# A conditioned hybrid decoder layer on 8 cores: w_ada staged in fp32 through three rotating buffers, w_in loaded by row blocks

## The chip, the cores and the metric

One Trainium2 chip, 8 cores, each running the same program on its own half of a sequence (4096 tokens and 32 tokens of halo). There is no exchange between cores. The metric is the device time of the slowest core in microseconds.

## What is computed

The reference, cut to what matters (D_MODEL 1024, batch 4, sequence 8192, w_ada 1024x3072, w_in 1024x2560):

```python
mod = jax.nn.silu(c) @ w_ada + b_ada
shift, scale, gate = jnp.split(mod, 3, axis=-1)
h = layer_norm(x) * (1.0 + scale[:, None, :]) + shift[:, None, :]
proj = h @ w_in + b_in
u_a, z_a, glu_b, z_b = proj[..., :o1], proj[..., o1:o2], proj[..., o2:o3], proj[..., o3:]
pooled = causal_multiscale_pool(u_a)
y_a = jnp.einsum("bsgc,gcd->bsgd", pooled, w_pool) + b_pool
y_a = y_a.reshape(y_a.shape[0], y_a.shape[1], D_POOL) * ls_pool * jax.nn.silu(z_a)
v = glu_b[..., :D_CONV] * jax.nn.sigmoid(glu_b[..., D_CONV:])
v = causal_depthwise_conv(v, w_dw, b_dw)
v = jax.nn.silu(layer_norm(v) * ln_conv_g + ln_conv_b)
y_b = (v @ w_pw + b_pw) * jax.nn.silu(z_b)
y = jnp.concatenate([y_a, y_b], axis=-1) @ w_out + b_out
x = layer_norm(DEEPNORM_ALPHA * x + gate[:, None, :] * y) * ln_post_g + ln_post_b
```

All inputs are fp32 in HBM. The kernel multiplies in bf16.

## The kernel before

**Tiles.** Each core goes through 8 tiles of 512 tokens. A tile is normalised (`LN1`), transposed on PE (`TR`), projected by w_in in 20 groups of 128 columns (`ip_group`, L737: 8 matmuls of 128x512 into one PSUM bank), pooled (`POOLING`, on POOL and DVE), convolved (`CV`: 21 taps as diagonal matmuls on PE, L849, and 10 taps on DVE, L855), normalised again (`ST`), projected by w_pw (`PW`), and by w_out with the final layer norm (`OPF`). The back half of tile k-1 is interleaved with the front half of tile k. Projection groups m0 to m3 are u_a, m4 to m7 z_a, m8 to m15 the GLU pair, m16 to m19 z_b. In the first tile the same groups are also run for the 32 halo tokens (128x32 matmuls from `hTh`).

**Preamble.** Before the first projection the modulation must be known. The activation silu(c) is spread into `rep`; `mm_mod` (L648) multiplies it with the 8 row blocks of w_ada, 6 matmuls of 128x512 for each, accumulating in PSUM banks pF0 to pF5, and `mm_modb` (L657) adds the bias. DVE extracts the diagonals (L687), reduces them to the columns `modcol` (L691, L694), forms `bprow` (L698, L699), and then scales the first tile's `hT` and `hTh` (`MODT`, L552, L556). The gate part of the modulation stays in banks pF4 and pF5 until DVE has multiplied all 8 row blocks of w_out by it (`fold`, L717 and L722). Banks are handed out in turn, so the 512-wide groups m0 and m1 use pF4 and pF5.

**Transfers.** x, its reloads for the residual and the stores go through SP's queue, and so do the small inputs. The weights go through POOL's queue and are cast from fp32 to bf16 on the way. w_ada's 8 row blocks go to 8 places that are free in the preamble: one in `win`, one in `ubuf`, two in `wout`, four in `arena`. w_in follows in five blocks of 512 columns, each over all 8 row blocks; then, once `modcol` is there, w_pool, w_out in 8 row blocks, w_pw and gpb. The buffer `win` holds w_ada block 0, so no w_in transfer is issued before the matmuls of that block have read it.

**Order.** The operations are recorded in program order with their reads and writes; `_schedule` then lists them engine by engine with estimated costs, the longest remaining path first. Semaphore waits follow from the dependences. `after_issue` keeps operations of one engine in a given order, and `after` is a plain dependence: the first two w_ada transfers wait for the first five x loads. Each engine runs its list in order, SP's transfers too.

```python
wa = [win[:].rearrange("p a b -> p (a b)")[:, 8 * DIN - WA:8 * DIN],
      ubuf[:].rearrange("p a b -> p (a b)").bitcast(BF16)[:, 0:WA],
      wout[:].rearrange("p a b -> p (a b)")[:, 0:WA],
      wout[:].rearrange("p a b -> p (a b)")[:, WA:2 * WA]] + [arena[:, i * WA:(i + 1) * WA] for i in range(4)]
```

## Time and profile before

| | |
|---|---|
| median of 3 runs | 858.39 us (856.91 to 858.75) |
| profiled execution, its own time | 858.93 us |
| its span on the slowest core (core 2) | 857.4 us |
| spans of the 8 cores | 850.9 to 857.4 us |
| busy share PE, DVE, ACT, POOL | 80%, 66%, 40%, 38% |
| mean granted clock of TensorE, core 2 | 0.919 |
| moved by DMA, core 2 | 66.61 MB, 22783 packets |

The span runs from the first to the last instruction of a core; the execution's own time is 1.5 us longer. Busy shares are averages over the whole span. The 40 slices of the page are 21.4 us each. The bytes and GB/s of a transfer that casts are counted at the size that is written (bf16), half of the fp32 size that is read. Names such as `arena<-w_ada` mean a transfer or operation that writes the first and reads the second; lines are those of the code above.

### The profile page before, as it was taken

How to read it: one execution, taken by the hardware profiler on the slowest of the kernel's cores; microseconds unless marked ns; L12 is line 12 of the kernel's file. 1: busy time of each engine (PE TensorE's matmuls, PEld its weight loads, DVE VectorE, ACT ScalarE, POOL GpSimd, SP SyncE). 2: the span in 40 equal slices, each digit the busy share in tenths (PEclk: the TensorE clock that was granted, in tenths of full speed). 3: DMA queues.
4: the chain of work that ended last, by engine and by line, in shares of the span. 5: the costliest groups of instructions: out<-in, count | busy, mean ns of one | idle time of the engine just before them, and what ended most of it. 6: DMA issues, size and time to landing. Idle time of an engine off the chain costs nothing.

```text
span 857.4 us, 10383 instructions; the slowest of 8 cores (850.9 to 857.4 us)
## 1 busy us (share of the span) xinstructions
PE 688.8 (80%) x3206; PEld 296.0 (35%) x3206; DVE 566.3 (66%) x1008; ACT 346.1 (40%) x443; POOL 328.0 (38%) x324
## 2 busy tenths in 40 slices
PE   0444236979998989889989898999988998999482
PEld 0212113434344434434443344434433443444130
DVE  5387052598459965997599759974885578640456
ACT  4320102149524832474248323842275236622311
POOL 2203004006261655165526542563346243634311
PEclk9965768989999999999999999899999999999886
DMA  7999970002013111321132112211201030112003
GB/s 172 193 195 210 159 146 0 1 26 74 1 58 124 67 49 50 122 76 49 50 105 93 50 49 99 98 51 50 99 25 49 28 121 1 50 50 99 24 25 123
DMA packets 22783, 66.61 MB, mean 78 GB/s; under 512 B 2468, under 2 KB 8228, under 8 KB 22600
## 3 DMA queue, kind: packets, MB, share of 16 engines
q1 hardware_dynamic: 14024, 50.61, 17.0%
q0 software_dynamic: 8704, 15.34, 11.5%
q8 instruction: 26, 0.43, 0.2%
q14 instruction: 29, 0.24, 0.1%
HBM read 63.45 MB, written 16.78 MB: 94 GB/s over the span
## 4 chain that ended last, share of the span: by engine, by line
PE 31%; DVE 23%; issue 14%; DMA 12%; POOL 12%; ACT 8%; DVEq 1%; POOLq 0%; SPq 0%; ACTq 0%
DVE pF L855 17%; PE pF L931 10%; PE pF L737 8%; PE pF L849 6%; DMA arena<-w_ada 5%; DMA wout<-w_out 4%; PE pF L905 3%; POOL scr L795 2%; POOL scr L800 2%; ACT arena L895 2%; PE pF L933 2%; POOL scr L805 1%; DMA fbuf<-x 1%; POOL fbuf L952 1%; POOL arena L892 1%
## 5 line engine op out<-in xcount | busy, mean ns | idle before, releaser
L737 PE MATMUL pF<-hT,win 128*128 128x512 bf16 x1280 | 304.6, 397 | 65.1 <-DVE wout L722 29.5
L855 DVE SCALAR_TENSOR_TENSOR pF<-vbuf,colt,pF 128x512 f32<-128x512 bf16 x280 | 199.7, 752 | 25.2 <-PE pF L849 10.0
L737 PEld LDWEIGHTS pF<-hT,win 128*128 128x128 bf16 x1280 | 126.8, 101 | 231.6 <-issue 101.0
L849 PE MATMUL pF<-vbuf,diag 128*128 128x512 bf16 x712 | 155.4, 379 | 0.0
L931 PE MATMUL pF<-wout,arena 128*128 128x512 bf16 x512 | 121.2, 380 | 1.0 <-DVE arena L909 1.0
L938 DVE SCALAR_TENSOR_TENSOR fbuf<-fbuf,pF 128x512 f32<-128x512 f32 x64 | 44.0, 687 | 90.2 <-PE pF L933 87.7
L849 PEld LDWEIGHTS pF<-vbuf,diag 128*128 128x128 bf16 x712 | 68.5, 97 | 84.8 <-issue 1.6
L795 POOL TENSOR_TENSOR scr<-ubuf 128x543 f32<-128x543 f32 x32 | 35.9, 1121 | 151.9 <-ACT ubuf L753 146.3
L578 ACT ACTIVATE hT<-pT,modcol 128x512 bf16<-128x512 bf16 x56 | 41.8, 776 | 91.5 <-PE pT L568 88.0
L948 ACT ACTIVATE fbuf<-fbuf,fnm,frs 128x1024 f32<-128x1024 f32 x32 | 39.7, 1240 | 96.3 <-DVE fnm L508 96.3
L496 POOL TENSOR_SCALAR fve<-fmv 128x1 f32<-128x1 f32 x32 | 8.0, 250 | 175.9 <-DVE fmv L945 169.7
L952 POOL TENSOR_TENSOR fbuf<-fbuf,gpbt 128x1024 f32<-128x1024 f32 x28 | 65.8, 2349 | 17.6 <-ACT fbuf L948 17.6
L955 POOL TENSOR_TENSOR fbuf<-fbuf,gpbt 128x1024 f32<-128x1024 f32 x28 | 67.3, 2404 | 4.3 <-POOL fbuf L952 0.4
L931 PEld LDWEIGHTS pF<-wout,arena 128*128 128x128 bf16 x512 | 47.6, 98 | 58.6 <-issue 6.9
L769 ACT ACTIVATE arena<-pF,colt 128x512 bf16<-128x512 f32 x32 | 21.8, 687 | 92.7 <-PE pF L737 92.7
L905 PE MATMUL pF<-arena,wpw 128*128 128x512 bf16 x128 | 35.9, 441 | 27.9 <-ACT arena L895 25.9
L814 DVE SCALAR_TENSOR_TENSOR arena<-scr,ubuf 128x512 bf16<-128x512 f32 x32 | 29.0, 908 | 36.4 <-POOL scr L810 21.2
L942 DVE BATCH_NORM_STATS2 fst<-fbuf 128x6 f32<-128x512 f32 x64 | 44.3, 692 | 5.2
L753 ACT ACTIVATE ubuf<-pF,colt 128x512 f32<-128x512 f32 x32 | 22.2, 694 | 44.4 <-PE pF L737 44.4
L539 ACT ACTIVATE xn<-xin,lnm,lrs 128x1024 bf16<-128x1024 f32 x30 | 35.8, 1238 | 4.3 <-DVE lnm L508 3.1
L785 DVE SCALAR_TENSOR_TENSOR vbuf<-pF,colt,arena 128x512 bf16<-128x512 f32 x32 | 23.3, 748 | 21.1 <-PE pF L737 16.1
L745 POOL COPY vbuf<-vbuf 128x128 bf16<-128x128 bf16 x7 | 4.0, 565 | 86.6 <-DVE pF L855 86.6
...
## 6 DMA issues: line engine op xcount, KB each, us to landing
...
wout<-w_out POOLq DMA_DIRECT2D x8, 256.0 KB, 34.1
...
```

The costliest lines, as they stand in the source:

```text
L578: P.op("act", lambda e, c=c, bank=bank: e.activation(out=hT[:, c, :], in_=bank[:, (c % 2) * 512:(c % 2 + 1) * 512], func=AF.Identity, bias ...
L737: ins = e.matmul(bank[:, 0:n], lhsT=win[:, kc, m * 128:(m + 1) * 128], rhs=src[:, kc, n0:n0 + n], start=(kc == 0), stop=(kc == 7))
L795: P.op("pool", lambda e, A=A, src=src: e.tensor_tensor(out=A[:, 1:W], in0=src[:, 1:W], in1=src[:, 0:W - 1], op=ALU.add), reads=[b_ubuf[g]] ...
L849: ins = e.matmul(bank[:], lhsT=diag[:, j, t, :], rhs=vbuf[:, j, HL - (KW - 1) + t:HL - (KW - 1) + t + TT], start=(t == 0), stop=(t == npe ...
L855: P.op("dve", lambda e, j=j, t=t, bank=bank: e.scalar_tensor_tensor(out=bank[:], in0=vbuf[:, j, HL - (KW - 1) + t:HL - (KW - 1) + t + TT], ...
L905: ins = e.matmul(bank[:], lhsT=wpw[:, ki, mo * 128:(mo + 1) * 128], rhs=lnv[:, ki, :], start=(ki == 0), stop=(ki == 3))
L931: e.matmul(bank[:], lhsT=lhs, rhs=wout[:, kc, h * 512:(h + 1) * 512], start=(kc == 0), stop=False)
L938: P.op("dve", lambda e, h=h, bank=bank, r=r: e.scalar_tensor_tensor(out=fbuf[r][:, h * 512:(h + 1) * 512], in0=fbuf[r][:, h * 512:(h + 1) ...
L942: P.op("dve", lambda e, h=h, r=r: e.bn_stats(out=fst[r][:, h, :], in_=fbuf[r][:, h * 512:(h + 1) * 512]), reads=[b_fbuf[r]], writes=[b_fst ...
L948: P.op("act", lambda e, r=r: e.activation(out=fbuf[r][:], in_=fbuf[r][:], func=AF.Identity, bias=fnm[r][:], scale=frs[r][:]), reads=[b_fbu ...
L952: P.op(aff_eng, lambda e, r=r: e.tensor_tensor(out=fbuf[r][:], in0=fbuf[r][:], in1=gpbt[:, 0:D], op=ALU.mult), reads=[b_fbuf[r], b_gpbt], ...
L955: P.op(aff_eng, lambda e, r=r: e.tensor_tensor(out=fbuf[r][:], in0=fbuf[r][:], in1=gpbt[:, D:2 * D], op=ALU.add), reads=[b_fbuf[r], b_gpbt ...
```

## The change

w_ada is no longer cast on the way. Its 8 row blocks are transferred as fp32 by SP into three staging buffers in turn (two in `arena`, one in `wout`), 12 KB for each partition. After each transfer one engine casts the block to bf16: DVE blocks 0, 3 and 6, ACT blocks 1, 4 and 7, POOL blocks 2 and 5. The bf16 blocks go to three places in turn (in `diag`, in `ubuf`, in `arena`), from which `mm_mod` reads. So block k is transferred when block k-3 has been cast, and cast when the matmuls of block k-3 are done. w_in stays on POOL's queue with its cast, in 8 row blocks of 128x2560 in place of 5 column blocks, no longer behind w_ada, and every projection group now waits for all 8 of them.

```diff
--- before.py
+++ after.py
@@ -402,7 +402,7 @@
         modcol = sb("modcol", [128, 24], F32); b_modcol = Buf("modcol")
         bmask = sb("bmask", [128, 4], F32); b_bmask = Buf("bmask")
 
-        win = sb("win", [128, 8, DIN], BF16); b_win = [Buf("win%d" % i) for i in range(5)]
+        win = sb("win", [128, 8, DIN], BF16); b_win = [Buf("win%d" % i) for i in range(8)]
         wout = sb("wout", [128, 8, D], BF16); b_wout = [Buf("wout%d" % i) for i in range(8)]
         wpw = sb("wpw", [128, 4, 512], BF16); b_wpw = Buf("wpw")
         wpool = sb("wpool", [128, 4, 128], BF16); b_wpool = Buf("wpool")
@@ -475,12 +475,13 @@
             return colt[:, c:c + n]
 
         WA = 3 * D
-        wa = [win[:].rearrange("p a b -> p (a b)")[:, 8 * DIN - WA:8 * DIN],
+        stg = [arena[:, 0:2 * WA].bitcast(F32), arena[:, 2 * WA:4 * WA].bitcast(F32),
+               wout[:].rearrange("p a b -> p (a b)")[:, 0:2 * WA].bitcast(F32)]
+        stg_bufs = [b_sza + b_szb + b_sig, b_pooled + b_cbf + b_csq, b_wout[0:6]]
+        wa = [diag[:].rearrange("p a b c -> p (a b c)")[:, 0:WA],
               ubuf[:].rearrange("p a b -> p (a b)").bitcast(BF16)[:, 0:WA],
-              wout[:].rearrange("p a b -> p (a b)")[:, 0:WA],
-              wout[:].rearrange("p a b -> p (a b)")[:, WA:2 * WA]] + [arena[:, i * WA:(i + 1) * WA] for i in range(4)]
-        wa_bufs = [list(b_win), b_ubuf, b_wout[0:3], b_wout[3:6],
-                   b_sza + b_szb[0:2], b_szb[2:4] + b_sig, b_pooled + b_cbf[0:2], b_cbf[2:4] + b_csq]
+              arena[:, 4 * WA:5 * WA]]
+        wa_bufs = [[b_diag[0]], b_ubuf, b_yb + b_lnv[0:2]]
         yav = [arena[:, (8 + i) * 4 * TT:(9 + i) * 4 * TT] for i in range(2)]
         rowbf_bufs = b_ya[0] + b_ya[1]
         rep = msq[:].bitcast(BF16).rearrange("p (a b) -> p a b", b=128)
@@ -637,18 +638,25 @@
             rd = []
             return rd, [t]
         wa_ops = []
+        cast_eng = ("dve", "act", "pool")
         for k in range(8):
-            trd, twr = throttle()
-            wa_ops.append(P.op("pool", lambda e, k=k: e.dma_start(out=wa[k], in_=w_ada[k * 128:(k + 1) * 128, :]),
-                               reads=trd, writes=wa_bufs[k] + twr, dma=True, stream="wa%d" % k,
+            wa_ops.append(P.op("sp", lambda e, k=k: e.dma_start(out=stg[k % 3], in_=w_ada[k * 128:(k + 1) * 128, :]),
+                               writes=stg_bufs[k % 3], dma=True, stream="stg%d" % (k % 3),
                                after_issue=wa_ops[-1:], after=(x_load_ops[0:5] if k < 2 else ())))
+            ce = cast_eng[k % 3]
+            if ce == "act":
+                P.op("act", lambda e, k=k: e.activation(out=wa[k % 3], in_=stg[k % 3], func=AF.Identity),
+                     reads=stg_bufs[k % 3], writes=wa_bufs[k % 3])
+            else:
+                P.op(ce, lambda e, k=k: e.tensor_copy(out=wa[k % 3], in_=stg[k % 3]),
+                     reads=stg_bufs[k % 3], writes=wa_bufs[k % 3])
 
             def mm_mod(e, k=k):
                 for j in range(6):
-                    ins = e.matmul(pF[j][:], lhsT=rep[:, k, :], rhs=wa[k][:, j * 512:(j + 1) * 512],
+                    ins = e.matmul(pF[j][:], lhsT=rep[:, k, :], rhs=wa[k % 3][:, j * 512:(j + 1) * 512],
                                    start=(k == 0), stop=False)
                 return ins
-            P.op("pe", mm_mod, reads=rep_bufs + wa_bufs[k], writes=b_pF)
+            P.op("pe", mm_mod, reads=rep_bufs + wa_bufs[k % 3], writes=b_pF)
 
         def mm_modb(e):
             for j in range(6):
@@ -661,12 +669,11 @@
         bank_ctr[0] = 0
 
         prev = None
-        for g in (0, 1, 3, 2, 4):
+        for k in range(8):
             trd, twr = throttle()
-            prev = P.op("pool", lambda e, g=g: e.dma_start(
-                out=win[:, :, g * 512:(g + 1) * 512],
-                in_=w_in[:, g * 512:(g + 1) * 512].rearrange("(k p) n -> p k n", p=128)),
-                reads=trd, writes=[b_win[g]] + twr, dma=True, after_issue=[wa_ops[7], prev])
+            prev = P.op("pool", lambda e, k=k: e.dma_start(out=win[:, k, :], in_=w_in[k * 128:(k + 1) * 128, :]),
+                        reads=trd, writes=[b_win[k]] + twr, dma=True, after_issue=[prev],
+                        after=(x_load_ops[0:5] if k < 2 else ()))
         for j in range(4):
             def mk_diag(e, j=j):
                 for t in range(KW):
@@ -737,7 +744,7 @@
                     ins = e.matmul(bank[:, 0:n], lhsT=win[:, kc, m * 128:(m + 1) * 128],
                                    rhs=src[:, kc, n0:n0 + n], start=(kc == 0), stop=(kc == 7))
                 return ins
-            last_ip_op[0] = P.op("pe", mm, reads=src_bufs + [b_win[m // 4]], writes=[bb],
+            last_ip_op[0] = P.op("pe", mm, reads=src_bufs + b_win, writes=[bb],
                                  name="IP.m%d.n%d" % (m, n), after_issue=after_issue)
             return bank, bb
 
```

The planner orders the changed program anew. Three places matter.

**SP's and POOL's queues in the preamble.** L528 and L529 are x loads of the next tile, L923 and L930 reloads of x, L642 and L643 w_ada, L666 and L674 w_in, L706 and L713 w_out. First POOL before:

```order
L642 DMA win<-w_ada 128x3072 [waits s0,s3,s5,s6,s7]
L642 DMA ubuf<-w_ada 128x3072
L642 DMA wout<-w_ada 128x3072 x2
L642 DMA arena<-w_ada 128x3072 x4
L666 DMA win<-w_in 128x8x512 [waits s11,s14]
L666 DMA win<-w_in 128x8x512 x4
L703 DMA wpool<-w_pool 128x4x128 [waits s2]
L706 DMA wout<-w_out 128x1024 x8
L708 DMA wpw<-w_pw 128x4x512
L710 DMA gpbt<-gpb 128x2048 [waits s9,s2]
```

SP of the change, behind the small inputs and six x loads (L529, L930):

```order
L643 DMA arena<-w_ada 128x3072 [waits s0,s3,s5,s6,s7]
L643 DMA arena<-w_ada 128x3072
L643 DMA wout<-w_ada 128x3072
L529 DMA xin<-x 128x1024 [waits s10,s2]
L529 DMA xin<-x 128x1024 [waits s10] x2
L643 DMA arena<-w_ada 128x3072 [waits s11,s2]
L643 DMA arena<-w_ada 128x3072 [waits s13,s10]
L643 DMA wout<-w_ada 128x3072 [waits s14,s1]
L529 DMA xin<-x 128x1024 [waits s5,s10,s2]
L643 DMA arena<-w_ada 128x3072 [waits s11,s2]
L643 DMA arena<-w_ada 128x3072 [waits s13,s10]
L529 DMA xin<-x 128x1024 [waits s10] x3
```

POOL of the change:

```order
L674 DMA win<-w_in 128x2560 [waits s0,s3,s5,s6,s7]
L674 DMA win<-w_in 128x2560 x7
L651 CAST arena<-wout 128x3072 [waits s14]
L651 CAST arena<-wout 128x3072 [waits s14,s17,s1]
L497 TENSOR_SCALAR lve<-lmv 128x1 [waits s10,s2]
L500 TENSOR_TENSOR lrs<-lve,nhalf 128x1 [waits s1]
L710 DMA wpool<-w_pool 128x4x128 [waits s2]
L713 DMA wout<-w_out 128x1024 x8
L715 DMA wpw<-w_pw 128x4x512
L717 DMA gpbt<-gpb 128x2048 [waits s9,s2]
```

w_ada has moved from POOL to SP, where four x loads of tile 1 stand among its 8 blocks and the others follow; POOL's first transfers are w_in's, and two casts stand behind them.

**DVE from the modulation to the folds.** L694 and L701 end the modulation columns, L552 and L553 scale `hT`, L556 and L557 `hTh`, L717 and L724 fold w_out's first four blocks, L722 and L729 the others. Before:

```order
L694 TENSOR_SCALAR modcol<-modcol 128x8 [waits s2]
L698 TENSOR_TENSOR bprow<-pF,gpbt 1x512 [waits s9]
L699 TENSOR_TENSOR bprow<-pF,gpbt 1x512
L552 TENSOR_SCALAR hT<-hT,modcol 128x512 [waits s2]
L552 TENSOR_SCALAR hT<-hT,modcol 128x512 x7
L556 TENSOR_SCALAR hTh<-hTh,modcol 128x32 x8
L532 BN_STATS lst<-xin 128x6 [waits s6]
L533 BN_STATS lst<-xin 128x6
```

Further down, before:

```order
L508 SCALAR_TENSOR_TENSOR lnm<-lmv,lrs 128x1 [waits s1]
L717 SCALAR_TENSOR_TENSOR wout<-wout,colt,pF 128x512 [waits s26]
L717 SCALAR_TENSOR_TENSOR wout<-wout,colt,pF 128x512
L717 SCALAR_TENSOR_TENSOR wout<-wout,colt,pF 128x512 [waits s27,s2]
L717 SCALAR_TENSOR_TENSOR wout<-wout,colt,pF 128x512
L717 SCALAR_TENSOR_TENSOR wout<-wout,colt,pF 128x512 [waits s28,s2]
L717 SCALAR_TENSOR_TENSOR wout<-wout,colt,pF 128x512
```

The change:

```order
L701 TENSOR_SCALAR modcol<-modcol 128x8 [waits s2]
L705 TENSOR_TENSOR bprow<-pF,gpbt 1x512 [waits s9]
L706 TENSOR_TENSOR bprow<-pF,gpbt 1x512
L553 TENSOR_SCALAR hT<-hT,modcol 128x512 [waits s2]
L553 TENSOR_SCALAR hT<-hT,modcol 128x512 x4
L724 SCALAR_TENSOR_TENSOR wout<-wout,colt,pF 128x512 [waits s24,s2]
L724 SCALAR_TENSOR_TENSOR wout<-wout,colt,pF 128x512
L724 SCALAR_TENSOR_TENSOR wout<-wout,colt,pF 128x512 [waits s25,s2]
L724 SCALAR_TENSOR_TENSOR wout<-wout,colt,pF 128x512
L553 TENSOR_SCALAR hT<-hT,modcol 128x512
L724 SCALAR_TENSOR_TENSOR wout<-wout,colt,pF 128x512 [waits s26,s2]
L724 SCALAR_TENSOR_TENSOR wout<-wout,colt,pF 128x512
```

and the end of the folds:

```order
L729 TENSOR_TENSOR wout<-wout,pF 128x512 [waits s29,s2]
L729 TENSOR_TENSOR wout<-wout,pF 128x512
L553 TENSOR_SCALAR hT<-hT,modcol 128x512
L729 TENSOR_TENSOR wout<-wout,pF 128x512 [waits s30,s2]
L729 TENSOR_TENSOR wout<-wout,pF 128x512
L557 TENSOR_SCALAR hTh<-hTh,modcol 128x32
L729 TENSOR_TENSOR wout<-wout,pF 128x512 [waits s31,s2]
L729 TENSOR_TENSOR wout<-wout,pF 128x512
L557 TENSOR_SCALAR hTh<-hTh,modcol 128x32 x7
L509 SCALAR_TENSOR_TENSOR lnm<-lmv,lrs 128x1 [waits s1]
L533 BN_STATS lst<-xin 128x6 [waits s7]
```

Before, all of `hT` and `hTh` are scaled ahead of the first fold; in the change three of the eight `hT` blocks and all of `hTh` stand behind folds, which wait for w_out's transfers.

**PE, the first projection groups.** Rows with `hT` are groups of tile 0, those with `hTh` of the halo. Before (the row that waits for s21 and s10 is m4, the first of the two that wait for s2 is m0, the fifth group):

```order
L737 MATMUL pF<-hTh,win 128x32 [waits s20,s2]
L737 MATMUL pF<-hTh,win 128x32 x31
L737 MATMUL pF<-hT,win 128x512 [waits s10]
L737 MATMUL pF<-hT,win 128x512 x7
L737 MATMUL pF<-hT,win 128x512 [waits s10]
L737 MATMUL pF<-hT,win 128x512 x7
L737 MATMUL pF<-hT,win 128x512 [waits s21,s10]
L737 MATMUL pF<-hT,win 128x512 x7
L737 MATMUL pF<-hT,win 128x512 [waits s10]
L737 MATMUL pF<-hT,win 128x512 x7
L737 MATMUL pF<-hT,win 128x512 [waits s2]
L737 MATMUL pF<-hT,win 128x512 x15
```

The change (the first row is m0):

```order
L744 MATMUL pF<-hT,win 128x512 [waits s12,s15,s16,s18,s19,s20,s21,s22,s2]
L744 MATMUL pF<-hT,win 128x512 x7
L744 MATMUL pF<-hTh,win 128x32 [waits s2]
L744 MATMUL pF<-hTh,win 128x32 x7
L744 MATMUL pF<-hT,win 128x512 x8
L744 MATMUL pF<-hTh,win 128x32 x8
L744 MATMUL pF<-hT,win 128x512 [waits s10]
L744 MATMUL pF<-hT,win 128x512 x7
L744 MATMUL pF<-hTh,win 128x32 x8
L744 MATMUL pF<-hT,win 128x512 [waits s10]
L744 MATMUL pF<-hT,win 128x512 x7
L744 MATMUL pF<-hTh,win 128x32 x8
```

Before, the groups m2 to m5 and four halo groups precede m0, which is the first to use a bank that the folds read; in the change m0 comes first of all groups, and m1 to m7 follow it.

## Rows read from the trace of the kernel before

**Rows 1.** View of all cores: span, mean granted TensorE clock.
```profile
core 2: 857.4 us, clock 0.919
```

**Rows 2.** The page's 40 slices, DMA: busy tenths of the 16 engines.
```profile
DMA  7999970002013111321132112211201030112003
```

**Rows 3.** View of waits, 0 to 160 us: us in total, times, longest.
```profile
PE pF L737 <- DVE wout L722: 29.5, 1, 29.5
...
DVE wout L717 <- DMA wout<-w_out: 21.4, 3, 20.8
```

**Rows 4.** PE in order of time, 65 to 178 us.
```profile
65.21 1.97 PE L648 MATMUL pF<-arena,msq 128*128 128x512 bf16 x6 [3.22 <-DMA arena<-w_ada]
67.32 2.71 PE L657 MATMUL pF<-arena,onesbf 1*128 1x512 bf16 x6
...
121.22 8.44 PE L737 MATMUL pF<-hT,win 128*128 128x512 bf16 x32 [29.54 <-DVE wout L722]
129.50 1.44 PE L737 MATMUL pF<-hTh,win 128*128 128x32 bf16 x48
132.19 3.61 PE L737 MATMUL pF<-hT,win 128*128 128x512 bf16 x16 [1.25 <-ACT arena L973]
...
142.01 16.88 PE L737 MATMUL pF<-hT,win 128*128 128x512 bf16 x64 [5.82 <-DVE tmp L979]
...
159.59 18.33 PE L849 MATMUL pF<-vbuf,diag 128*128 128x512 bf16 x84
```

**Rows 5.** View of w_ada's transfers: duration of the issue, first and last start.
```profile
L642 POOL DMA_DIRECT2D arena<-w_ada x4: 576/589/602, 16.6 to 18.1; - x4
...
L642 POOL DMA_DIRECT2D win<-w_ada x1: 796/796/796, 14.2 to 14.2; - x1
...
DMA to landing us min/median/max: 9.0/29.5/46.8
```

**Rows 6.** The same view of w_out's transfers.
```profile
L706 POOL DMA_DIRECT2D wout<-w_out x8: 536/564/721, 77.4 to 81.5; - x8
...
DMA to landing us min/median/max: 30.9/34.1/38.0
```

**Rows 7.** Windows: length, busy PE, PEld, DVE, ACT, POOL, clock, DMA share, GB/s.
```profile
10.00:12.00 2.00, 0.00 (x0) 0.00 (x0) 1.29 (x2) 1.25 (x1) 0.00 (x0) 1.00 1.04 347
14.00:16.00 2.00, 0.04 (x2) 0.07 (x3) 1.89 (x5) 1.24 (x1) 1.80 (x3) 1.00 0.04 16
52.00:56.00 4.00, 1.22 (x6) 0.51 (x6) 3.89 (x20) 2.28 (x3) 0.00 (x0) 0.93 1.05 167
92.00:104.00 12.00, 0.00 (x0) 0.00 (x0) 0.00 (x0) 0.59 (x2) 0.00 (x0) 0.70 1.14 155
```

**Rows 8.** Groups of instructions by form: count, busy us, mean ns, idle before.
```profile
L539 ACT ACTIVATE xn<-xin,lnm,lrs 128x1024 bf16<-128x1024 f32 x30 | 35.8, 1238 | 4.3 <-DVE lnm L508 3.1 <-PE pT L568 1.2
...
L673 DVE TENSOR_SCALAR diag<-ident,colt 128x128 bf16<-128x128 bf16 x124 | 20.5, 251 | 0.0
...
L952 POOL TENSOR_TENSOR fbuf<-fbuf,gpbt 128x1024 f32<-128x1024 f32 x28 | 65.8, 2349 | 17.6 <-ACT fbuf L948 17.6
...
L603 DVE CAST arena<-fbuf 1x1024 bf16<-1x1024 f32 x3 | 1.9, 676 | 1.3 <-DMA fbuf<-rows 1.3
```

**Rows 9.** DVE in order of time: start us, us, engine, line, operation, count.
```profile
77.27 2.82 DVE L552 TENSOR_SCALAR hT<-hT,modcol 128x512 bf16<-128x512 bf16 x8
...
108.39 2.91 DVE L717 SCALAR_TENSOR_TENSOR wout<-wout,colt,pF 128x512 bf16<-128x512 bf16 x4 [20.81 <-DMA wout<-w_out]
...
118.40 2.67 DVE L722 TENSOR_TENSOR wout<-wout,pF 128x512 bf16<-128x512 bf16 x4 [0.28 <-DMA wout<-w_out]
```

**Rows 10.** POOL in order of time, the two small operations of a layer norm.
```profile
86.24 1.08 POOL L499 TENSOR_TENSOR lrs<-lve,nhalf 128x1 f32<-128x1 f32 x2
```

**Rows 11.** Windows, 140 to 150 us, columns as in rows 7.
```profile
140.00:150.00 10.00, 7.99 (x24) 3.08 (x25) 2.92 (x11) 2.75 (x4) 0.56 (x2) 0.66 0.00 0
```

**Rows 12.** DVE in order of time, before the first taps.
```profile
159.22 2.73 DVE L834 SCALAR_TENSOR_TENSOR arena<-pF,colt,arena 128x512 bf16<-128x512 f32 x4 [2.92 <-PE pF L831]
```

## The prediction

> **What bounds the kernel now.** The view of all cores comes first: the slowest core's span is 857.4 us [rows 1], the profiled execution's own time 858.93 us, 0.5 us above the median of the three runs, 858.39 us. My sum is made against the profiled execution and then moved down by those 0.5 us. The page's 40 slices say where the change acts: the DMA row stands at 9 from 21 us to about 107 us, drops in the sixth slice, and is low for the other six sevenths of the span [rows 2]. The edit touches only what happens before that, plus whatever order the planner makes of it. The view of waits then names the place where the preamble ends: PE stands still once for 29.5 us until the DVE has folded the last block of w_out, and that DVE line waited 21.4 us for w_out itself [rows 3]. PE goes on at 121.2 [rows 4]. I call this moment the **gate**. From the gate on the tiles follow each other in the same order in both kernels, apart from some groups of the first tile, so what the change is worth is how far it moves the gate, plus what it changes in the first tile.
>
> What sets the gate is a line of transfers. Eight w_ada blocks are issued from 14.2 to 18.1 and the last lands 46.8 us after its issue, at 65.0 [rows 5]. The modulation columns follow from it, and the first w_out transfer is issued at 77.4; the eight of them take 30.9 to 38.0 us to land [rows 6], because w_in is in front of them in the same queue. The wait is thus no idle transfer time. The DMA engines work without a break up to the gate, and the computation of the columns (65.0 to 77.4) is hidden under w_in.
>
> **The change, part by part.**
>
> *Transfers up to the last w_ada block.* Now w_in goes out on POOL at the same moment as w_ada on SP. Both share the DMA engines, so w_ada lands last instead of first. Call its landing T1. The bytes that are read until then: w_ada 1024 x 3072 x 4 bytes = 12.58 MB, w_in 1024 x 2560 x 4 = 10.49 MB, and the four x loads (128 x 1024 x 4 = 0.524 MB) that stand before the last w_ada issue on SP, 2.10 MB; together 25.2 MB. The other x loads now come behind w_ada, in the gap below. The rate: while w_ada ran alone (52 to 56) the view of windows shows 167 GB/s, counted at the bf16 size, so 334 GB/s read; while w_in ran alone in pieces of 512 columns (92 to 104) 155, so 310 read; x loads alone, which cast nothing, reached 347 (10 to 12) [rows 7]. The new transfers have long rows (12 KB and 10 KB instead of w_in's 2 KB), so the nearest row is the 334, with x loads mixed in; I take 330. 25.2 / 0.330 = 76.4 us. The flow begins at 16 (14 to 16 shows 16 GB/s [rows 7]), and I allow 1 us for the last landing: **T1 = 93.4**. With 347 it is 89.6, with 310 it is 98.3.
>
> A rule speaks to the row length. The Trainium skill (DMA: Bandwidth & Descriptors, Specifications) says that line rate needs transfers of 512 B or more; by it w_in's 2 KB rows were at full rate already and the row blocks bring nothing. The 334 and 310 [rows 7] speak against it, for a small gain; by the rule alone w_in would take 33.8 us instead of 31.8, T1 95.4 instead of 93.4, and the sum would be 2 us higher.
>
> *From T1 to the first w_out issue.* Before, 77.4 - 65.0 = 12.4 us [rows 5, 6]. New on this path is the cast of block 7, on ACT: 1024 columns take 1.24 us [rows 8], so 3072 some 3.6 us. The six matmuls behind it then start with a cold clock, 2.7 us instead of 1.98 [rows 4]: +0.7. Sum: T1 + 16.7. Diag 0 (31 writes at 251 ns is an upper 5.1 us, overlapped as before) and the DVE cast of block 6 (676 ns for 1024 columns, so about 2 us [rows 8]) end before block 7 is accumulated. POOL's cast of block 5, at 2.35 us for 1024 columns [rows 8] some 7 us, starts about 10 us before T1 and so costs nothing; were it twice as slow it would cost about 3.
>
> *w_out.* Now nothing is in front of it, and nothing is under it either: the DMA engines have only five x loads (8 us) between T1 and T1 + 18. This is where the cover goes. The flow starts 2 us after an issue (14.2 to 16, as above), so w_out from T1 + 18.7. Before, eight blocks landed from 77.4 + 30.9 = 108.3 to 81.5 + 38.0 = 119.5: seven blocks of 0.524 MB in 11.2 us, 1.6 us each [rows 6]. First landing T1 + 20.5, last T1 + 31.7. The DVE folded from 108.4 to 121.1, 12.7 us, paced by the landings [rows 9]; now three scalings of hT (0.36 us each by 2.82 us for eight [rows 9]) stand between the folds, +1.1. The gate: between T1 + 33.0 and T1 + 34.5, I take **T1 + 33.5 = 126.9**, against 121.2: **+5.7 us**.
>
> *PE around the gate.* Before, PE did four groups of the first tile (82 to 92) while it waited; now all of them stand behind the gate, since the hT scalings are queued on DVE behind folds. Behind the gate it had four groups (8.44 us [rows 4]), halo groups, two more groups, and then a stall of 5.82 us for DVE's tmp chain, which follows the pooling on POOL, to 142.0, 20.8 after the gate. Now: eight groups and four halo groups. A warm group of eight matmuls is 8 x 0.218 = 1.75 us (84 of the convolution in 18.33), a halo group 0.24 (48 matmuls in 1.44), so 8.44 + 4 x 1.75 + 4 x 0.24 = 16.4 us; then 2.5 us to the next 512-wide group (129.66 to 132.19 [rows 4]) and two groups, 3.5; the group that stalled comes at 22.4. The pooling chain, longer by the two small POOL operations now in it (1.1 us [rows 10]), is ready at about 22 as well. So the four groups fill the old stall, and +1.6 is left. Given back: after the stall the clock was granted at 0.66 (140 to 150 [rows 11]), and 64 matmuls took 16.9 us where 64 x 0.218 = 14.0 is the warm price; with no stall, -2.9. Two halo groups are new there (+0.5), and two of the four small L831 groups go behind the convolution (-0.35 of the 0.70 between 158.89 and 159.59). The convolution starts 37.3 after the gate instead of 38.4 [rows 4]. The DVE taps that bind next then hold two L834 operations that were in front of them, half of 2.73 us [rows 12], +1.4. Net +0.3, which I call **0**, with bounds of -3 (only the clock's gain) and +3 (the four groups' excess and the two L834 operations, no gain).
>
> Sum: +5.7, so 864.6 for the profiled execution and **864.1** beside the median. The bounds of the rate alone give T1 from 89.6 to 98.3, so +1.9 to +10.6.
>
> **The rivals.**
>
> *No change to speak of,* the edit hidden by its own gain in rate. The gate is back at 121.2 if T1 = 87.7, a rate of 25.2 / 70.7 = 356 GB/s. From 348 to 365 the result is within 1.7 us of now, 857 to 860 (0.2%, about what a measurement of this kernel can tell). For it: 347 stands in [rows 7], where nothing is cast, and half of the read bytes now are not. Against it: no stretch of [rows 7] reaches 348, and the other half is still cast, at 334 or less.
>
> *Faster.* Transfers that need no cast flow better than the casting ones, over 365 GB/s, say 385: 65.5 us, T1 = 82.5, gate at 116, -5, 853.4. It decides from 365 on. It needs the limit to be in the cast and not in the reading, and far above the 347. A part of the -3 of the clock could help it too. The Trainium skill (HBM Reference, Specifications (TRN2)) gives an effective 358 GB/s per core; the trace's 347 agrees, and by that figure this rival can't happen and the best result is T1 = 87.4, no change.
>
> *The staging stalls.* Three buffers: block k waits on SP until block k-3 is cast, the x loads stand in the same queue, and POOL's casts come behind eight issues. While w_in flows, a pause on SP costs nothing, since w_in uses the engines. Once w_in is through, two pauses of a cast and a restart (7 + 2 us [rows 7, 8]) could come, which puts T1 9 to 18 us later than now forecast and the time at 873 to 882. Against it: block 7 needs only the cast of block 4, two blocks (9 us) earlier.
>
> **How the numbers follow.** Forecast, slower by 1.7 to 11 us: 0.56. Stalled staging, slower still: 0.10. No change: 0.18. Faster: 0.16, in which the mechanism with the rate has about 0.10 and an unforeseen gain in the first tile the rest. So slower by over 0.2% is 0.66, within 0.2% is 0.18, faster 0.16. The range from 856.5 to 873 takes in the no-change case, the mild end of the fast one, and the stalled one up to its lower price; one in ten is left out on either side.
>
> **What would show it.** In the trace of the changed kernel: w_ada's last landing (T1) near 93 and w_in's before it; ACT's cast of 3072 columns near 3.4 us; first w_out issue 16.7 us after T1, with the DMA share near zero just before; w_out's issue to landing a few us instead of 31 to 38; the gate near 127 and the first convolution matmul near 164 against 159.6; and from there the same distance between tiles. It is wrong if T1 is under 88 (rate), if PE waits long between gate and convolution (first tile), or if gaps open in the DMA share before T1 (staging).

## The result, and the profile after

| | before | after |
|---|---|---|
| time, median | 858.46 us (856.91 to 860.44) | **868.78 us** (867.93 to 869.41) |
| ratio, 95% interval | | **1.0118** (1.0107 to 1.0130) |
| span of the profiled execution, slowest core | 857.4 (core 2) | 867.2 (core 0) |
| mean span of the eight cores | 853.9 | 863.2 |

The change makes the kernel 10.3 us slower. The forecast was 5.7 us slower, 864.1, with a range to 873.0. In some runs one die ran at a lower clock; those are left out of every comparison below.

The view of all cores of the changed kernel, which answers to [rows 1]:

```profile
core 0: 867.2 us, clock 0.922
```

The clock is what it was (0.919 before on the slowest core); the time is not lost there. The page's slices, which answer to [rows 2]:

```profile
DMA  6999592000203120421042203110301030112003
```

Before, the second to fifth slice stood at 9 and the sixth at 7. Now the fifth has a dent (5), and the sixth is full (9). Windows of 4 us on core 0 show what the dent is (columns as in [rows 7]: the last three are clock, DMA share and GB/s):

```profile
80.00:84.00 4.00, 2.58 (x6) 0.61 (x4) 0.00 (x0) 0.00 (x0) 0.00 (x0) 0.64 1.03 337
84.00:88.00 4.00, 0.90 (x3) 0.38 (x4) 1.92 (x7) 0.38 (x2) 2.74 (x1) 0.79 1.03 345
...
96.00:100.00 4.00, 1.81 (x5) 0.72 (x6) 3.51 (x17) 3.08 (x2) 0.91 (x2) 0.50 0.05 20
100.00:104.00 4.00, 3.85 (x13) 1.00 (x11) 3.13 (x20) 0.00 (x0) 0.00 (x0) 0.50 0.46 135
104.00:108.00 4.00, 1.59 (x15) 1.32 (x13) 4.00 (x17) 0.00 (x0) 0.00 (x0) 0.50 0.00 0
```

The last of w_in lands at 83.4 and the last of w_ada, which is not cast, at 95; from 84 to 88 w_ada is alone, at 345 GB/s. Then the engines have little to do while the modulation is computed (the 0.46 from 100 to 104 are x loads), and nothing of w_in flows while w_out is waited for. That is the lost cover. In order of time on core 0, ACT, then DVE:

```profile
95.18 2.76 ACT L648 ACTIVATE ubuf<-arena 128x3072 bf16<-128x3072 f32 x1 [4.89 <-DMA arena<-w_ada]
```
```profile
109.69 0.17 DVE L701 TENSOR_SCALAR modcol<-modcol 128x8 f32<-128x8 f32 x1
111.00 1.73 DVE L553 TENSOR_SCALAR hT<-hT,modcol 128x512 bf16<-128x512 bf16 x5
120.38 1.41 DVE L724 SCALAR_TENSOR_TENSOR wout<-wout,colt,pF 128x512 bf16<-128x512 bf16 x2 [7.65 <-DMA wout<-w_out]
...
131.71 1.29 DVE L729 TENSOR_TENSOR wout<-wout,pF 128x512 bf16<-128x512 bf16 x2
```

The DVE waited 20.8 us for w_out before [rows 9] and waits 7.65 now, but it starts to wait 25 us later (at 112.7 on core 0 for 87.6 on core 2 before). The view of w_out's transfers, against [rows 6]:

```profile
L713 POOL DMA_DIRECT2D wout<-w_out x8: 536/563/631, 111.4 to 115.1; - x8
...
DMA to landing us min/median/max: 8.8/12.5/16.4
```

And PE in order of time, against [rows 4]: the gate at 133.5, the first convolution 37.1 us behind it.

```profile
133.53 3.19 PE L744 MATMUL pF<-hT,win 128*128 128x512 bf16 x7 [27.93 <-DVE hTh L557]
...
149.81 1.44 PE L744 MATMUL pF<-hTh,win 128*128 128x32 bf16 x48
152.72 8.58 PE L744 MATMUL pF<-hT,win 128*128 128x512 bf16 x39 [1.46 <-ACT arena L980]
...
170.60 18.33 PE L856 MATMUL pF<-vbuf,diag 128*128 128x512 bf16 x82
188.76 0.59 PE L838 MATMUL pF<-arena,wpool 128*128 128x512 bf16 x2
193.34 6.37 PE L744 MATMUL pF<-hT,win 128*128 128x512 bf16 x16 [3.98 <-DVE arena L841]
```

The cores differ by up to 8 us at the gate, so the whole of it is better read as means over the eight cores. This table is taken from the views in order of time (start of the last operation on the modulation columns; start of the first fold of w_out; end of the last one; start of the first and second tile's convolution; start of the last one's; span), for all kernels of this study. The first seven columns are from one profiled execution each, the last is the median of the series:

| kernel | columns | first fold | folds end | conv. 0 | conv. 1 | conv. 7 | span | median us |
|---|---|---|---|---|---|---|---|---|
| before | 74.7 | 106.8 | 119.6 | 157.4 | 244.1 | 764.8 | 853.9 | 858.5 |
| **after** | 107.2 | 116.1 | 128.8 | 166.7 | 257.1 | 774.5 | 863.2 | 868.8 |
| e1 row blocks only | 74.6 | 104.4 | 116.8 | 155.0 | 242.1 | 761.8 | 850.9 | 856.3 |
| e2b staged, w_in behind | 76.5 | 103.3 | 115.8 | 153.8 | 240.2 | 759.5 | 848.1 | 852.7 |
| e3 row blocks and order | 108.3 | 117.3 | 130.0 | 167.6 | 258.0 | 777.6 | 866.3 | 870.7 |
| e5 after, w_out first | 107.0 | 112.5 | 125.8 | 163.6 | 253.9 | 771.3 | 860.0 | 865.3 |
| e6 after, hT first | 104.5 | 113.5 | 128.1 | 166.9 | 253.1 | 772.2 | 860.8 | 866.3 |
| e4 before + copy | 76.3 | 106.2 | 125.1 | 135.6 | 222.2 | 740.8 | 829.3 | 833.5 |
| e10 e1 + copy | 75.1 | 103.7 | 123.6 | 144.9 | 231.9 | 750.3 | 839.1 | 843.3 |
| e8 e2 + copy | 79.0 | 104.9 | 125.1 | 146.1 | 232.5 | 751.5 | 840.4 | 847.0 |
| e7 after + copy | 107.7 | 116.3 | 133.6 | 157.8 | 244.5 | 763.2 | 852.1 | 858.6 |
| e9 e4 + folds behind | 75.6 | 113.4 | 159.5 | 116.0 | 205.6 | 724.5 | 813.1 | **818.1** |
| e11 e9, staged | 79.1 | 117.1 | 163.2 | 119.7 | 209.8 | 728.2 | 816.8 | 822.5 |

Before to after: the end of the folds moves by +9.2, the first convolution by +9.3, the second by +13.0, the last by +9.7, the span by +9.3.

### The profile page after: what moved, and what is told of

Its sections match the earlier page's. It is cut to its first block, busy times and chain, and to the rows that moved or that the text cites. A ratio compares the mean times of both kernels' runs of the same rounds, so it can differ in the third digit from the quotient of the medians.

```text
span 867.2 us, 10343 instructions; the slowest of 8 cores (859.9 to 867.2 us)
## 1 busy us (share of the span) xinstructions
PE 675.9 (78%) x3144; PEld 294.7 (34%) x3206; DVE 569.0 (66%) x1011; ACT 351.4 (41%) x444; POOL 329.5 (38%) x321
## 4 chain that ended last, share of the span: by engine, by line
PE 37%; DVE 21%; DMA 12%; issue 12%; POOL 11%; ACT 6%; DVEq 0%; POOLq 0%; SPq 0%; ACTq 0%
DVE pF L862 16%; PE pF L744 15%; PE pF L938 10%; DMA arena<-w_ada 9%; PE pF L856 7%; PE pF L912 2%; POOL scr L802 2%; POOL scr L807 2%; PE pF L940 2%; DMA wout<-w_out 2%; POOL fbuf L959 2%; ACT arena L902 2%; DMA fbuf<-x 1%; POOL scr L812 1%; POOL arena L899 1%
## 5 line engine op out<-in xcount | busy, mean ns | idle before, releaser
L744 PE MATMUL pF<-hT,win 128*128 128x512 bf16 x1254 | 300.2, 394 | 64.3 <-DVE hTh L557 27.9
L744 PEld LDWEIGHTS pF<-hT,win 128*128 128x128 bf16 x1280 | 125.8, 101 | 224.9 <-issue 93.8
L938 PE MATMUL pF<-wout,arena 128*128 128x512 bf16 x492 | 118.4, 380 | 2.1 <-DVE arena L916 1.0
L945 DVE SCALAR_TENSOR_TENSOR fbuf<-fbuf,pF 128x512 f32<-128x512 f32 x64 | 43.9, 687 | 90.4 <-PE pF L940 88.2
L533 DVE BATCH_NORM_STATS2 lst<-xin 128x6 f32<-128x512 f32 (+1 forms) x31 | 20.7, 667 | 46.0 <-DMA xin<-x 46.0
L912 PE MATMUL pF<-arena,wpw 128*128 128x512 bf16 x126 | 30.8, 393 | 25.3 <-ACT arena L902 24.1
L569 PE MATMUL pT<-ident,xn 128*128 128x128 bf16 x256 | 21.1, 241 | 23.6 <-ACT hT L575 13.5
L899 POOL TENSOR_TENSOR arena<-arena,rstd 128x512 bf16<-128x512 bf16 x32 | 36.6, 1176 | 0.0
```

Source lines behind the costliest of these rows:

```text
L744: ins = e.matmul(bank[:, 0:n], lhsT=win[:, kc, m * 128:(m + 1) * 128], rhs=src[:, kc, n0:n0 + n], start=(kc == 0), stop=(kc == 7))
L899: P.op("pool", lambda e, j=j: e.tensor_tensor(out=cbf[:, j, :], in0=cbf[:, j, :], in1=rstd[:], op=ALU.mult), reads=[b_cbf[j], b_rstd], wri ...
L912: ins = e.matmul(bank[:], lhsT=wpw[:, ki, mo * 128:(mo + 1) * 128], rhs=lnv[:, ki, :], start=(ki == 0), stop=(ki == 3))
L938: e.matmul(bank[:], lhsT=lhs, rhs=wout[:, kc, h * 512:(h + 1) * 512], start=(kc == 0), stop=False)
L945: P.op("dve", lambda e, h=h, bank=bank, r=r: e.scalar_tensor_tensor(out=fbuf[r][:, h * 512:(h + 1) * 512], in0=fbuf[r][:, h * 512:(h + 1) ...
```

## The experiments

### e1: row blocks alone

```diff
-        for g in (0, 1, 3, 2, 4):
+        for k in range(8):
...
-            prev = P.op("pool", lambda e, g=g: e.dma_start(
-                out=win[:, :, g * 512:(g + 1) * 512],
-                in_=w_in[:, g * 512:(g + 1) * 512].rearrange("(k p) n -> p k n", p=128)),
-                reads=trd, writes=[b_win[g]] + twr, dma=True, after_issue=[wa_ops[7], prev])
+            prev = P.op("pool", lambda e, k=k: e.dma_start(out=win[:, k, :], in_=w_in[k * 128:(k + 1) * 128, :]),
+                        reads=trd, writes=[b_win[k]] + twr, dma=True, after_issue=[wa_ops[7], prev])
...
-            last_ip_op[0] = P.op("pe", mm, reads=src_bufs + [b_win[m // 4]], writes=[bb],
+            last_ip_op[0] = P.op("pe", mm, reads=src_bufs + b_win, writes=[bb],
```

> The kernel before with one thing changed: w_in comes in eight blocks of 128 rows instead of five column groups, still issued behind all of w_ada. If the length of the rows (10 KB instead of 2 KB) is worth something, w_in lands 1 to 3 us sooner and the gate (the first convolution matmul less its 37 us) moves by no more than that: 855 to 858 us. If the row blocks themselves cost, because every matmul of the first tile now waits for the last of w_in, the time is above 860 and the gate later than 123 us on core 2. My theory, in which the order of transfers is what costs in the change, says no measurable difference here.

Measured: 856.3 us, ratio 0.9969 (0.9954 to 0.9984). The first fold comes 2.4 us sooner (104.4 for 106.8), and the rest follows. By the prediction's 334 against 310 GB/s, 10.49 MB take 31.4 us at the one and 33.8 at the other, 2.4 us less. The trace of e1 agrees: from 92 to 99 us, on the five cores that then move nothing but w_in, it is read at 334 to 350 GB/s, while the column groups are read at 310 to 322 on the eight cores of before; on the mean the last of w_in lands at 100.9 instead of 103.7. My "no measurable difference" was wrong by that.

### e2 and e2b: staging, but w_in behind w_ada

```diff
-                        after=(x_load_ops[0:5] if k < 2 else ()))
+                        after=[wa_ops[6]])
```

> The changed kernel with all three staging buffers and its casts, but every issue of w_in waits until block 6 of w_ada has landed, so that w_ada comes first as before the change. Order theory (w_in's 10.5 MB ahead of the last of w_ada is what moves the gate): the last of w_ada lands near 64 to 68 us, w_in fills the time that w_out waited in before, the gate is back at 118 to 124 us and the time within 3 us of the kernel before, 856 to 861 us. Staging theory (the fp32 buffers, the casts on three engines and the SP queue are what costs): w_ada alone stalls on its buffers and on the casts, the gate stays near 130 us and the time at 865 to 870 us.

The first series left only two times that can be compared (851.15 and 852.83), so it was run again:

> The same kernel as the one with w_in held back behind w_ada, for an interval: its first runs gave 851.2 and 852.8 us undisturbed. Expected 851 to 853 us against 858.5 to 859 of the kernel before. That is 7 us less than before, where the order theory asked only for no loss; if it holds, staging in fp32 itself gains some microseconds when the order of transfers is left as it was. At 856 or above the first two runs were lucky.

Measured: 852.71 us, ratio 0.9935 (0.9921 to 0.9950). Three fp32 buffers, casts on three engines and SP's queue are all in it, and it is 16 us faster than the changed kernel. The order theory holds, though the time is below the 856 to 861 us that it asked for: the changed kernel's pieces other than the order are a gain here. PE in order of time on core 0 of the first series:

```profile
70.38 1.89 PE L569 MATMUL pT<-ident,xn 128*128 128x128 bf16 x16
101.22 1.01 PE L744 MATMUL pF<-hTh,win 128*128 128x32 bf16 x32 [28.95 <-DMA win<-w_in]
102.59 8.52 PE L744 MATMUL pF<-hT,win 128*128 128x512 bf16 x31 [0.36 <-ACT ubuf L972]
116.83 8.43 PE L744 MATMUL pF<-hT,win 128*128 128x512 bf16 x31 [5.71 <-DVE wout L729]
```

The wait for w_out is there as before, but w_in's flow lies under it.

### e3: the order alone

```diff
+        wq = [None]
         for k in range(8):
             trd, twr = throttle()
+            wq.append(P.op("pool", lambda e, k=k: e.dma_start(out=win[:, k, :], in_=w_in[k * 128:(k + 1) * 128, :]),
+                           writes=[b_win[k]], dma=True, after_issue=wq[-1:],
+                           after=(x_load_ops[0:5] if k < 1 else ())))
             wa_ops.append(P.op("pool", lambda e, k=k: e.dma_start(out=wa[k], in_=w_ada[k * 128:(k + 1) * 128, :]),
```

The edit is made to the kernel before. w_in comes in the row blocks of e1, its loop behind w_ada is gone, and w_ada's block 0 goes to `diag`, since `win` is now filled at the same time.

> No staging: w_ada is cast by its transfers as before the change, into eight places, but on the one queue each row block of w_in is put ahead of a block of w_ada, so the last of w_ada comes last as in the changed kernel. Order theory: the last of w_ada lands at 91 to 97 us and the whole gate is late by the same 8 to 12 us as in the changed kernel: 865 to 870 us. Staging theory: without staging buffers and casts the loss goes, 856 to 861 us. Order of w_out's transfers behind them is that of the changed kernel.

Measured: 870.72 us, ratio 1.0146 (1.0119 to 1.0174), columns at 108.3, folds' end at 130.0. No staging and no cast by an engine is in this kernel, and it has the whole loss: 14.4 us over e1, from which it differs by the order. With e2b this settles which part of the change costs: not the three fp32 buffers, but that w_in's 10.5 MB go ahead of the last of w_ada.

The kernel before measured 857.8 to 859.1 us in the four series of this study, so medians can be set side by side to about 1 us. A chain in which each kernel differs from the next by one part gives their prices: row blocks -2.2 (858.5 to 856.3), staging -3.6 (to 852.7), order +16.1 (to 868.8), +10.3 in all. That they add up is by construction; that the order costs 14.4 without staging and 16.1 with it is an independent check.

### e5: what held up w_out

```diff
-        prev = P.op("pool", lambda e: e.dma_start(out=wpool[:], in_=w_pool.rearrange("g c d -> c g d")),
-                    reads=[b_modcol], writes=[b_wpool], dma=True, after_issue=[prev])
         for k in range(8):
             prev = P.op("pool", lambda e, k=k: e.dma_start(out=wout[:, k, :], in_=w_out[k * 128:(k + 1) * 128, :]),
                         reads=[b_modcol], writes=[b_wout[k]], dma=True, after_issue=[prev])
+        wout_last = prev
+        prev = P.op("pool", lambda e: e.dma_start(out=wpool[:], in_=w_pool.rearrange("g c d -> c g d")),
+                    reads=[b_modcol], writes=[b_wpool], dma=True, after_issue=[prev])
...
-                     writes=[b_fbuf[r]], dma=True)
+                     writes=[b_fbuf[r]], dma=True, after=([wout_last] if k == 0 else ()))
```

> The changed kernel with w_out put ahead of its two competitors: w_pool's 512 short packets go behind w_out on the same queue, and the first reloads of x wait for the last of w_out. These two are what I hold responsible for the 4.7 us by which w_out landed later after its issue than I forecast. If so, the first of w_out lands 3 to 5 us sooner (near 116 us on core 0 instead of 120.2), the gate moves by the same and the time is 863 to 866 us. If w_out's latency has another cause (its own path, or the other cores), the gate does not move and the time stays at 867 to 870 us, or goes up, because the next input tile now starts later.

Measured: 865.34 us, ratio 1.0082 (1.0055 to 1.0109). The interval touches that of the changed kernel; the trace is clearer. First fold at 112.5 instead of 116.1 on the mean, on core 0 at 114.11 instead of 120.38, convolution 3.1 us sooner, mean span 3.3 us less. So the two competitors were 3 to 3.6 us of the loss. Of the 3.6 at the first fold, 2.4 are a shorter way from w_out's first issue to the fold (4.8 us on the mean for 7.2), and 1.2 an earlier issue (107.7 for 108.9), since the issue of w_pool, 0.93 us on POOL, is no longer in front. The DMA view of the changed kernel between 110 and 116 on core 0 shows them (packets, MB, share of the 16 engines):

```profile
DMA packets 767, 1.17 MB, mean 194 GB/s; under 512 B 492, under 2 KB 492, under 8 KB 767
...
q1 hardware_dynamic: 270, 0.97, 47.7%
q0 software_dynamic: 497, 0.19, 33.0%
```

q1 is the two reloads of x. q0 is w_pool and the first of w_out: 492 of its 497 packets are under 512 B, and its 0.19 MB took two thirds of the engines' time that q1's 0.97 MB took. This is a pair of edits at once; which of the two weighs more was not tried.

### e6: the scalings of hT ahead of the folds

```diff
-                     reads=[b_hT[c], b_modcol], writes=[b_hT[c]])
+                     reads=[b_hT[c], b_modcol], writes=[b_hT[c]], prio=200.0)
...
-                     reads=[b_hTh[c], b_modcol], writes=[b_hTh[c]])
+                     reads=[b_hTh[c], b_modcol], writes=[b_hTh[c]], prio=200.0)
```

> The changed kernel with a high priority on the modulation of hT and hTh (L553, L557), so that VectorE does all sixteen of them ahead of the folds of w_out, as it did before the change; the transfers are the same as in the changed kernel. The planner then also puts the halo products and the first 32 matmuls on TensorE ahead of the wait. Order-of-work theory: the 4 us that the first tile takes longer in the changed kernel (90.3 us instead of 86.5 between the first two convolutions) come from this order and go away, and work of 8 us that now stands behind the gate is done inside the wait, so the first convolution is 3 to 8 us sooner after w_out's landing: 858 to 864 us. Transfer theory (only the late w_out matters, and the longer first tile comes from the transfers that are still running in it): 866 to 870 us, with 90 us still between the first two convolutions.

Measured: 866.34 us, ratio 1.0096 (1.0074 to 1.0119), an interval that touches the changed kernel's, at the edge of what the transfer theory allows, but without the 90 us between the convolutions that it asks for. One half of each theory holds. PE on core 0:

```profile
112.10 9.17 PE L744 MATMUL pF<-hT,win 128*128 128x512 bf16 x32
...
129.46 9.01 PE L744 MATMUL pF<-hT,win 128*128 128x512 bf16 x32 [7.74 <-DVE wout L729]
...
151.35 16.90 PE L744 MATMUL pF<-hT,win 128*128 128x512 bf16 x64 [6.35 <-DVE tmp L986]
...
168.95 18.33 PE L856 MATMUL pF<-vbuf,diag 128*128 128x512 bf16 x84
187.12 3.62 PE L744 MATMUL pF<-hT,win 128*128 128x512 bf16 x16
```

Nine us of matmuls are back inside the wait, and bring nothing: the stall of 6.35 us for DVE's tmp chain is back too, and the convolution starts at 166.9 on the mean, as after (166.7). But the distance to the second tile's falls from 90.4 to 86.2. In the changed kernel the planner had put two of the four pool products (L838) behind the convolution; their evictions (L841) stood behind 21 taps on DVE, and PE waited 3.98 us for them, the last row of its rows in the section above. DVE in the changed kernel:

```profile
175.41 17.13 DVE L862 SCALAR_TENSOR_TENSOR pF<-vbuf,colt,pF 128x512 f32<-128x512 bf16 x21 [3.79 <-PE pF L856]
192.45 1.40 DVE L841 SCALAR_TENSOR_TENSOR arena<-pF,colt,arena 128x512 bf16<-128x512 f32 x2
```

Here all four are ahead of the convolution and that wait is gone. The other kernels bear this out: where two or three of the four go behind the convolution (after, e3, e5, e9, e11), the first two convolutions are 89.5 to 90.5 us apart, and where none does, 86.1 to 87.0. Of the 4 us that e6 gains there, 2 are lost again in later tiles; its mean start of the last convolution is 2.2 us before the changed kernel's.

### e4: the gate's banks copied out of PSUM

```diff
+        for h in range(2):
+            P.op("act", lambda e, h=h: e.activation(out=fbuf[2][:, h * 512:(h + 1) * 512], in_=pF[4 + h][:],
+                                                    func=AF.Identity),
+                 reads=[b_pF[4 + h]], writes=[b_fbuf[2]])
...
-                                                     scalar=col(C_LS + k), in1=pF[4 + h][:],
+                                                     scalar=col(C_LS + k),
+                                                     in1=fbuf[2][:, h * 512:(h + 1) * 512],
...
-            P.op("dve", fold, reads=[b_wout[k], b_colt, b_pF[4], b_pF[5]], writes=[b_wout[k]])
+            P.op("dve", fold, reads=[b_wout[k], b_colt, b_fbuf[2]], writes=[b_wout[k]])
```

> The kernel before with ScalarE copying the two gate banks of PSUM into a free buffer in SBUF, from which the folds of w_out then read: TensorE no longer needs the folds to get its banks back. If the wait for w_out is what bounds the first tile of the kernel before, TensorE starts its products when w_in has landed, near 100 us, the first convolution comes at 140 to 150 us instead of 157 on the mean of the cores, and the time falls to 843 to 853 us. If the wait is only replaced by the next one (w_in's own landing near 101, the evictions and the halo chain on VectorE and GpSimd), the time stays within 3 us of the kernel before, 855 to 861 us. The folds from fp32 in SBUF may also take longer, and a planner that gets another order may lose some us in later tiles.

Measured: 833.5 us, ratio 0.9716 (0.9701 to 0.9731); 25 us faster than before, 9.5 more than I had expected at best. The wait of 29.5 us [rows 3] was never one for w_out's data, which nothing on PE needs until the first output product. It was one for two PSUM banks that the folds hold; ScalarE copies them now. With the copy PE starts on the first column group:

```profile
79.84 3.57 PE L742 MATMUL pF<-hT,win 128*128 128x512 bf16 x8 [8.40 <-DVE hT L552]
...
120.03 15.38 PE L742 MATMUL pF<-hT,win 128*128 128x512 bf16 x64 [16.26 <-DVE tmp L984]
```

The next wait is in the same rows: the halo chain (tmp, L984) is queued on DVE behind folds that wait for w_out.

### e7, e8, e10: the parts of the change once more, without the wait

e7 is the changed kernel, e8 is e2, and e10 is e1, each with e4's copy.

> The changed kernel with the same copy of the gate banks. If all that the change loses is by way of the folds' wait for w_out, then here, where TensorE does not wait for the folds, TensorE starts at 110 to 113 us, when the modulation is ready, and the time falls well below the changed kernel's, to 848 to 858 us; what is left between this and the kernel before with the copy is then the later end of w_ada itself (95 us instead of 65) less the earlier end of w_in (84 instead of 101), some 8 to 10 us. If instead the folds are not what TensorE waits for, no more than 3 us go: 865 us or more.

> The changed kernel with w_in held back behind w_ada (the variant that ran at 851 to 853 us undisturbed) and the copy of the gate banks as well. TensorE stood idle for 5.7 us ahead of the gate there, after 8.5 us of products done inside the wait; with the copy that stall goes, and up to 5 us with it: 843 to 849 us. If the evictions and the halo chain behind it end last, the 5 us are given back: 849 to 854 us. If the new order of the planner costs in later tiles, above 854.

> The kernel before with the copy of the gate banks and with w_in in eight row blocks instead of five column groups, behind w_ada as before. Without the copy the row blocks made no loss (856.3 against 858.5). If they cost nothing as such, this runs as the variant with the copy and column groups did, 832 to 836 us. My theory: the wait for w_out hid their cost. With the copy TensorE starts on the first column group at 80 us; with row blocks every product needs the last of w_in, near 100 us, so the start is 18 to 20 us later; part of it is caught up while the folds stand ahead of the halo chain: 842 to 850 us, first convolution 8 to 14 us later than with column groups.

Measured: e10 843.33 us, ratio 0.9833 (0.9813 to 0.9853); e8 847.01, 0.9873 (0.9856 to 0.9891); e7 858.58, 1.0004 (0.9984 to 1.0024). The expectations for e10 and e8 hold, and e7 is half a us over its upper end. But the 8 to 10 us that I gave for the rest between e7 and e4 were far too few: it is 25.1. Again each differs by one part: row blocks +9.8 (833.5 to 843.3), staging +3.7 (to 847.0), order +11.6 (to 858.6). So the wait for w_out hid the price of the row blocks. Every product needs the last of w_in, and without that wait PE's start shows it. On core 0 it is at 102.2 in e10, waiting for w_in, 22 us behind e4's, and in e8 19 us behind:

```profile
99.22 3.57 PE L749 MATMUL pF<-hT,win 128*128 128x512 bf16 x8 [30.59 <-DMA win<-w_in]
```

### e9 and e11: the version that beats both

```diff
-        for k in range(8):
-            def fold(e, k=k):
...
-            P.op("dve", fold, reads=[b_wout[k], b_colt, b_pF[4], b_pF[5]], writes=[b_wout[k]])
...
+        def FOLDS():
+            for k in range(8):
+                def fold(e, k=k):
...
+                P.op("dve", fold, reads=[b_wout[k], b_colt, b_fbuf[2]], writes=[b_wout[k]],
+                     after=[b_vbuf[3].last_w])
...
                 IP_glu(k)
+                if k == 0:
+                    FOLDS()
```

This is the kernel before with e4's copy and this edit.

> The kernel before with the copy of the gate banks, and the sixteen folds of w_out put on VectorE behind the first tile's halo products and gated values (recorded after them, and waiting for the last of these), since nothing needs the folded w_out before the first output product at some 180 us. In the variant with the copy alone TensorE still stood for 16.3 us (103.8 to 120.0 on core 0) because the halo chain on VectorE was queued behind folds that waited for w_out. If that queue is the cause, most of the 16 us go: first convolution at 120 to 126 us instead of 135.6 on the mean of the cores, the time 820 to 827 us. If w_in's last column groups or GpSimd's window sums bound the first tile there, the gain is under 5 us: 829 to 834 us.

Measured: **818.05 us, ratio 0.9530** (0.9514 to 0.9546), 40 us under the kernel before. PE on core 0:

```profile
97.25 1.44 PE L726 MATMUL pF<-hTh,win 128*128 128x32 bf16 x48
100.16 8.58 PE L726 MATMUL pF<-hT,win 128*128 128x512 bf16 x39 [1.46 <-ACT arena L962]
...
117.82 9.25 PE L838 MATMUL pF<-vbuf,diag 128*128 128x512 bf16 x41
```

That is 2 us under the lower end of what I expected. Of the 16.3 us of e4's stall none is left; the first convolution is at 116.0 on the mean, against 157.4 before. The folds now end at 159.5, and PE first reads the folded w_out later than that, at 187.9 on core 0.

> All that helped, together: w_ada staged in fp32 through three buffers as in the changed kernel, but w_in in five column groups and held back behind w_ada, the copy of the gate banks, and the folds behind the first tile's halo products. Against the same without staging (818.1 us) this tells what staging alone is worth. It ran 3.6 us under the unstaged kernel where both had row blocks (852.7 and 856.3). If that was a gain of staging, 813 to 816 us here; if it was the planner's order in tiles 4 to 6 (those tiles were shorter by 2 us together), which comes out anew for every kernel, 816 to 821 us.

Measured: 822.48 us, ratio 0.9587 (0.9570 to 0.9604). This is 1.5 us above both ranges that I gave: staging is no gain here but costs 4.4 us, and it costs 3.7 between e10 and e8, where it gained 3.6 between e1 and e2b. In these three staged kernels the columns come later (79.1 for 75.6, 79.0 for 75.1, 76.5 for 74.6). In e11 nothing hides that: PE starts on the columns, and its first convolution is 3.7 us later than e9's. In e8 it doesn't explain the loss: PE waits for w_in there, and the first convolution is only 1.2 us later than e10's, so the rest stays open.

Of e2b's gain 1.2 us are ahead of the first convolution and 1.6 in the tiles behind it (means of conv. 0 and span). The former fits the transfers: from 30 to 58 us SP's queue reads at 337 to 343 GB/s on the eight cores, w_ada and x uncast, where the kernel before reads at 330 to 336 from 30 to 60, w_ada's with its cast, and the first fold comes 1.1 us sooner than e1's. The latter looks like the planner's order, which came out anew; that was not isolated and stays open.

## Why the prediction was right in sign and too small

Point by point, by the prediction's own steps:

- **T1 = 93.4: right.** w_ada's last landing, read as the start of ACT's cast, is 95.2 on core 0 and 92.8 on the mean of the cores (90.3 to 95.2).
- **T1 to the first w_out issue, 16.7: right.** 16.1 on the mean (92.8 to 108.9). The cast took 2.76 us for the 3.6 that I had, and the two others 1.76 (DVE) and 2.74 (POOL) for 2 and 7: one operation of 3072 columns took less than three times the row of 1024 (3 x 1.24 on ACT), and my POOL row was one of two fp32 inputs.
- **w_out's first landing, 3.8 us after its issue: wrong.** It was 8.8 us on core 0; by the first fold, 7.2 on the mean. "The DMA engines have only five x loads" overlooked that x's first reloads (L930) wait only for the reduce (L698) that comes just before the last operation on the columns, and so are issued 2 to 3 us ahead of w_out, and that w_pool goes first in w_out's queue. Before, they were in the same places, but w_out had w_in in front of it anyway. This is 3.4 us; e5 took 2.4 of it away and 1.2 more by w_out's earlier issue, and what the last 1.0 is was not tried.
- **Pace of the folds, 13 us: right,** 12.7.
- **The gate, +5.7: it was +9.2.** I forecast 126.9; the folds end at 128.8 on the mean. The rest is in the base: I compared a forecast for a typical core with the 121.2 of the slowest core of before, while the mean of before was 119.6. A shift should be taken between means.
- **Gate to convolution, 37.3: right,** 37.1 on core 0, with the stall of 5.82 us filled as described. Between means it is 37.9 from the folds' end, for 37.8 before: no change, as in my sum. e6 shows the reasoning from the other side: with the four groups back inside the wait the stall returns and nothing is gained.
- **"The same distance between tiles": wrong twice.** The first to the second convolution went from 86.7 to 90.4, +3.7. I had read that two pool products go behind the convolution and booked a gain of 0.35 for it; their evictions stood behind 21 taps and PE waited 4 us. From there to the last convolution the changed kernel is 3.3 us faster (517.4 for 520.7), as is its end by 0.4. The three distances from conv. 3 to conv. 6 were 87.3, 88.3 and 87.2 before and are 86.5, 86.8 and 86.3 now, which makes 3.2 of it; they differ from kernel to kernel of this study, and their cause was not traced. The gain and the loss cancel, which is luck.
- **The range.** Its upper end was to cover a slow transfer (T1 at 98.3) or a mild stall of the staging. Neither came. Of the 4.6 us that the forecast was short (10.3 for 5.7), 3.5 are at the gate, from w_out's first landing and the base, and 1.0 is that the slowest core lost more than the mean (10.3 for 9.3). That 868.8 lies inside is owed to a margin that was meant for other errors.
- **The row length.** By the rule of the Trainium skill (DMA: Bandwidth & Descriptors, Specifications) that transfers of 512 B or more run at line rate, T1 would have been 95.4 and e1 no change. Measured are 92.8, and 2.4 us in e1, so between rows of 2 KB and 10 KB there is still some gain, and the measurement decides; the packets under 512 B in the fence of e5 agree with the rule's other side.
- **The rivals.** *No change* and *faster* needed 348 GB/s and more. w_ada uncast and alone (84 to 88 us) ran at 331 to 353 on the eight cores, 342 on the mean, little above the 334 of w_ada cast [rows 7]; the cast in the transfer cost two or three per cent of the rate. The Trainium skill (HBM Reference, Specifications (TRN2)) gives 358 GB/s as a core's effective bandwidth; the rates given here for one queue at work, 353 at most, stay under it. *Staging stalls*: e2b has the same three buffers and casts at full flow and its columns come 1.9 us later than e1's, not 9.
